# Output projection of a hybrid diffusion step: order of the first two tiles' products, place of the weight remainders, and reciprocals on turned columns

### What does this kernel compute?

```python
o_b = rms_norm(diff_attention(b_q, b_k_all, b_v_all, lam), b_out_gain) * (1.0 - lam_init)
...
mixed = jnp.concatenate([merge_heads(o_a), merge_heads(o_b), merge_heads(o_c)], axis=-1) * jax.nn.silu(u)
y = mixed @ w_out
x_new = x + gate[:, None, :] * rms_norm(y, g_post)
```

### What was edited?

TensorE takes all rounded-weight products of tile 0 and tile 1 first, then the turn of tile 2, then the weight-remainder products of tiles 0 and 1, with a turn behind each. All eight weight remainders are on VectorE, behind the mixing of tile 1 and the squares of tile 2. ScalarE puts the work of tile 1 between the last roundings of weights. The reciprocal is taken of 8 columns: the roots are the same along the 32 rows of a block, so a transpose by blocks of 32x32 puts them in columns, one column of each block is inverted, and a second transpose spreads it again.

```diff
--- before.py
+++ after.py
@@ -1576,6 +1576,8 @@
         bd = sb("b_out", [P, 2, KB, P])
         bsq = sb("b_sq", [P, KB, P])
         bst = sb("b_std", [P, 2, KB, P])
+        b_turned = sb("b_std_turned", [P, KB * P])
+        b_recip = sb("b_recip", [P, KB * P // 32])
         yst = sb("y_stats", [P, 3, T])
         m_hi = sb("mT_hi", [P, 2, KD, P], F32R)
         m_lo = sb("mT_lo", [P, 2, KD, P], F32R)
@@ -1587,19 +1589,13 @@
         def group(t):
             return 0 if t < TS else 1
 
-        BY_VECTOR = (2, 5)
-
         def wait_lo(eng, k):
 
-            if k in BY_VECTOR:
-                eng.wait_ge(s["o_wlo_dve"], BY_VECTOR.index(k) + 1)
-            else:
-                eng.wait_ge(s["o_wlo"], len([j for j in range(k + 1) if j not in BY_VECTOR]))
-
-        def lo_part(eng, k):
-            eng.wait_ge(s["o_whi"], k + 1)
-            eng.tensor_tensor(w_lo[:, k, :], wst[k][:, 0:D_MODEL], w_hi[:, k, :].bitcast(F32),
-                              ALU.subtract).then_inc(s["o_wlo_dve" if k in BY_VECTOR else "o_wlo"], 1)
+            eng.wait_ge(s["o_wlo"], k + 1)
+
+        def lo_part(dve, k):
+            dve.wait_ge(s["o_whi"], k + 1)
+            dve.tensor_tensor(w_lo[:, k, :], wst[k][:, 0:D_MODEL], w_hi[:, k, :].bitcast(F32), ALU.subtract).then_inc(s["o_wlo"], 1)
 
         @block.sync
         def _(sp):
@@ -1659,46 +1655,48 @@
             PARTS = ((m_hi, w_hi), (m_lo, w_hi), (m_hi, w_lo))
             HEADS_A, REST = range(KA), range(KA, KD)
 
-            def first_tile():
-
-                for n, (ks, q) in enumerate(((HEADS_A, 0), (HEADS_A, 1), (REST, 0), (REST, 1), (range(KD), 2))):
-                    if n in (0, 1):
-                        pe.wait_ge(s["o_mhiA" if n == 0 else "o_mloA"], 1)
-                    elif n in (2, 3):
-                        pe.wait_ge(s["o_mhiB" if n == 2 else "o_mloB"], 1)
-                    if n == 4:
+            def rounded_weights(t):
+
+                for n, (ks, q) in enumerate(((HEADS_A, 0), (HEADS_A, 1), (REST, 0), (REST, 1))):
+                    if n == 2 and t == 0:
                         turn(1)
+                    pe.wait_ge(s[("o_mhiA", "o_mloA", "o_mhiB", "o_mloB")[n]], t + 1)
                     for k in ks:
-                        if q == 0:
+                        if q == 0 and t == 0:
                             pe.wait_ge(s["o_whi"], k + 1)
-                        elif q == 2:
-                            wait_lo(pe, k)
                         for c in range(2):
                             cols = slice(c * NB, (c + 1) * NB)
-                            mm = pe.matmul(yp[0][:, cols], PARTS[q][0][:, 0, k, :], PARTS[q][1][:, k, cols],
-                                           start=(n == 0 and k == 0), stop=(n == 4 and k == KD - 1))
+                            pe.matmul(yp[t][:, cols], PARTS[q][0][:, t, k, :], PARTS[q][1][:, k, cols],
+                                      start=(n == 0 and k == 0), stop=False)
+
+            def weights_remainders(t):
+
+                for k in range(KD):
+                    wait_lo(pe, k)
+                    for c in range(2):
+                        cols = slice(c * NB, (c + 1) * NB)
+                        mm = pe.matmul(yp[t][:, cols], m_hi[:, t, k, :], w_lo[:, k, cols], start=False, stop=(k == KD - 1))
                 return mm
 
             turn(0)
-            for t in range(T):
-                if t == 1:
-                    turn(2)
-                    turn(3)
-                if t:
-                    pe.wait_ge(s["o_mloA"], t + 1)
-                    pe.wait_ge(s["o_mloB"], t + 1)
-                if t >= 2:
-                    pe.wait_ge(s["o_y1"], t - 1)
-                if t == 0:
-                    mm = first_tile()
-                for c in range(2 if t else 0):
+            for t in range(2):
+                rounded_weights(t)
+            turn(2)
+            for t in range(2):
+                weights_remainders(t).then_inc(s["o_acc"], 1)
+                turn(3 + t)
+            for t in range(2, T):
+                pe.wait_ge(s["o_mloA"], t + 1)
+                pe.wait_ge(s["o_mloB"], t + 1)
+                pe.wait_ge(s["o_y1"], t - 1)
+                for c in range(2):
                     cols = slice(c * NB, (c + 1) * NB)
                     for k in range(KD):
                         for q, (mm_, ww) in enumerate(PARTS):
                             mm = pe.matmul(yp[t % 2][:, cols], mm_[:, t % 2, k, :], ww[:, k, cols],
                                            start=(k == 0 and q == 0), stop=(k == KD - 1 and q == 2))
                 mm.then_inc(s["o_acc"], 1)
-                if t and t + 3 < T:
+                if t + 3 < T:
                     turn(t + 3)
 
         @block.scalar
@@ -1728,10 +1726,12 @@
             w_split(2)
             w_split(3)
             hi(0, "B")
-            for k in range(4, KD):
-                w_split(k)
+            w_split(4)
             b_std(1)
+            w_split(5)
             hi(1, "A")
+            w_split(6)
+            w_split(7)
             hi(1, "B")
             b_std(2)
             for t in range(T):
@@ -1748,12 +1748,6 @@
                     hi(t + 2, "A")
                     hi(t + 2, "B")
 
-        @block.gpsimd
-        def _(pool):
-            for k in range(KD):
-                if k not in BY_VECTOR:
-                    lo_part(pool, k)
-
         @block.vector
         def _(dve):
             do = Chain(dve, s["o_dve"])
@@ -1774,7 +1768,10 @@
             def mix_b(t):
                 b = t % 2
                 dve.wait_ge(s["o_bstd"], t + 1)
-                do(dve.reciprocal(bst[:, b, :, :], bst[:, b, :, :]))
+                row = bst[:, b, :, :].rearrange("p k t -> p (k t)")
+                do(dve.transpose(b_turned[:, :], row))
+                do(dve.reciprocal(b_recip[:, :], b_turned[:, ::32]))
+                do(dve.transpose(row.rearrange("p (b j) -> p b j", j=32), b_recip[:, :].unsqueeze(2).broadcast_to([P, KB * P // 32, 32])))
                 dve.scalar_tensor_tensor(out=bd[:, b, :, :], in0=bd[:, b, :, :], scalar=per["b_gain"][:, 0:1], in1=bst[:, b, :, :],
                                          op0=ALU.mult, op1=ALU.mult).then_inc(s["o_bn"], 1)
                 dve.wait_ge(s["o_bn"], t + 1)
@@ -1807,13 +1804,13 @@
             mix_b(0)
             lo(0, "B")
             b_diff(1)
-            lo_part(dve, BY_VECTOR[0])
-            lo_part(dve, BY_VECTOR[1])
             mix_a(1)
+            lo(1, "A")
             mix_b(1)
-            lo(1, "A")
             lo(1, "B")
             b_diff(2)
+            for k in range(KD):
+                lo_part(dve, k)
             for t in range(T):
                 if t + 3 < T:
                     b_diff(t + 3)
```

More of the change, by code:

```diff
@@ L1888 @@
            "a_nm", "a_exp", "a_scores", "a_out", "a_rs", "a_hiA", "a_hiB", "a_add", "a_last", "a_sum"]
-        + ["o_mixA", "o_mixB", "o_su0", "o_su1", "o_y", "o_x0", "o_x1", "o_st0", "o_st1", "o_wlo", "o_wlo_dve", "o_w0", "o_w1", "o_w2", "o_w3", "o_w4", "o_w5", "o_w6", "o_w7", "o_gp", "o_mloA", "o_mloB",
+        + ["o_mixA", "o_mixB", "o_su0", "o_su1", "o_y", "o_x0", "o_x1", "o_st0", "o_st1", "o_wlo", "o_w0", "o_w1", "o_w2", "o_w3", "o_w4", "o_w5", "o_w6", "o_w7", "o_gp", "o_mloA", "o_mloB",
            "o_turned", "o_y1", "o_acc", "o_bsq", "o_bn", "o_bss", "o_bstd", "o_mhiA", "o_mhiB", "o_whi", "o_sq", "o_std", "o_dve"]
```

### Where does the old version spend its time?

How to read it: one execution, slowest core, us unless ns; L and a number is a source line. 1 busy time by engine, 2 the same in 40 slices (tenths; PEclk the granted TensorE clock), 3 DMA queues, 4 the chain that set the end, 5 groups by cost and what they waited for, 6 DMA issues and landing times. The chain is left out here.

```text
span 2242.9 us, 30415 instructions
## 1 busy us (share of the span) xinstructions
PE 2035.5 (91%) x11441; PEld 1437.2 (64%) x11441; DVE 1358.6 (61%) x2240; ACT 876.2 (39%) x1844; POOL 955.1 (43%) x518
## 2 busy tenths in 40 slices
PE   3899999879999999979838999997799999999798
PEld 1788988655555555538717889886555555555386
DVE  1777200376887788777408772004867877887774
ACT  1532321544555555442115323115345555554321
POOL 0311210245888788840003113102368887887400
PEclk8999999888999999989969999999899999999899
DMA  7432321110111111033374323211101111000343
GB/s 284 132 108 74 90 76 57 36 46 7 20 20 23 25 20 20 14 110 116 111 270 132 113 74 90 77 51 36 46 7 20 20 31 22 17 19 14 113 124 101
DMA packets 188379, 155.05 MB, mean 69 GB/s; under 512 B 124797, under 2 KB 151873, under 8 KB 186177
## 3 DMA queue, kind: packets, MB, share of 16 engines
q1 hardware_dynamic: 185040, 152.56, 22.7%
q10 hardware_dynamic: 3184, 0.47, 0.1%
HBM read 114.58 MB, written 38.42 MB: 68 GB/s over the span
## 5 line engine op out<-in xcount | busy, mean ns | idle before, releaser
L1236 POOL TENSOR_TENSOR prob_sums<-prob_sums,probs 128x1024 f32<-128x1024 f32 x246 | 587.2, 2387 | 73.0 <-ACT probs L1401 44.6
L1401 ACT ACTIVATE probs<-scores 128x512 f32<-128x512 f32 x672 | 361.0, 603 | 374.2 <-PE scores L1296 159.5
L567 POOL TENSOR_TENSOR w_lo<-w_stage,w_hi 128x512 fp32r<-128x512 f32 (+2 forms) x112 | 132.2, 1212 | 756.9 <-ACT w_hi L477 756.9
L1452 DVE TENSOR_REDUCE neg_max_parts<-work 128x1 f32<-128x512 f32 (+1 forms) x640 | 395.9, 684 | 68.0 <-PE work L1274 62.6
L418 PE MATMUL z_acc<-w_hi,h_hi 128*128 128x512 f32 (+1 forms) x640 | 238.2, 372 | 12.8 <-DVE h_lo L586 10.0
L418 PE MATMUL z_acc<-w_lo,h_hi 128*128 128x512 f32 (+1 forms) x640 | 235.4, 368 | 0.0
L418 PE MATMUL z_acc<-w_hi,h_lo 128*128 128x512 f32 (+1 forms) x640 | 235.2, 367 | 0.0
L675 DVE SCALAR_TENSOR_TENSOR oc<-h_tr,oc 128x512 f32<-128x512 f32 x10 | 6.4, 692 | 329.5 <-ACT oc L525 329.5
L418 PE MATMUL z_acc<-h_hi,w_hi 128*128 128x512 f32 (+1 forms) x480 | 172.5, 359 | 0.0
L418 PE MATMUL z_acc<-h_hi,w_lo 128*128 128x512 f32 (+1 forms) x480 | 172.0, 358 | 0.0
L418 PE MATMUL z_acc<-h_lo,w_hi 128*128 128x512 f32 (+1 forms) x480 | 171.9, 358 | 0.0
(11 more groups left out here) (246 smaller groups left out, 3660.8 us busy)
## 6 DMA issues: line engine op xcount, KB each, us to landing
w_stage<-in_w_in SPq DMA_DIRECT2D x80, 256.0 KB, 3.0
mod_w<-in_w_mod SPq DMA_DIRECT2D x16, 1024.0 KB, 14.2
z_scratch<-z_out SPq DMA_DIRECT2D x60, 256.0 KB, 2.0
cv<-u_scratch SPq DMA_DIRECT2D x20, 512.0 KB, 6.4
mod_w<-in_w_mod SPq DMA_DIRECT2D x16, 512.0 KB, 21.0
u_scratch<-z_out SPq DMA_DIRECT2D x32, 256.0 KB, 2.0
out_y_sample<-y_tiles SPq DMA_DIRECT2D x16, 512.0 KB, 5.1
q_rawA<-z_scratch SPq DMA_DIRECT2D x16, 320.0 KB, 4.2
```

What stands on the lines that cost most here:

```text
L567: pool.tensor_tensor(w_lo[:, n % RING, 0:cols], stage[:, n % STAGES, 0:cols], w_hi[:, n % RING, 0:cols].bitcast(F32), ALU.subtract).then_i ...
L1236: ins = pool.tensor_tensor(a, a, pr[:, n % NPB, :], ALU.add)
L1401: act.activation(pr[:, n % NPB, c * NB:(c + 1) * NB], sc[m % SCORE_BANKS][:, :], ACT.Exp, scale=SCALE[u]).then_inc(s["a_exp"], 1)
L1452: dve.tensor_reduce(dst, src, AX_X, ALU.max, negate=True).then_inc(s["a_wkdve"], 1)
```

### What were the times without the change?

| | |
|---|---|
| time, median of 3 runs | 2248.53 us (2243.86 to 2248.62) |
| profiled execution, its own time | 2244.57 us |
| its span | 2242.9 us |
| PE busy | 2035.5 us (91%) |
| DVE (VectorE) busy | 1358.6 us (61%) |
| ACT (ScalarE) busy | 876.2 us (39%) |
| POOL (GpSimd) busy | 955.1 us (43%) |
| mean granted clock of TensorE | 0.954 |
| output stage of the second layer | from 2098.06 us to the end |
| weight remainder 128x1024 on POOL, x12 | 2.38 to 3.38 us each |
| the same on DVE, x4 | 3.41 to 3.42 us each |
| reciprocal of b_std on DVE, 128x256, x20 | 1.747 us each |

### What was expected?

TensorE was taken to set the end once tile 2 runs, so only tile 2's end counts: an unchanged start plus low clock, 2 us later per layer, less a quicker landing, gave 2251.5 us, range 2244 to 2257.

### What happened to the run time?

About level: a run takes 0.28% more time than it did.

The changed kernel took 2255.0 us (median of 11 runs, 2249.89 to 2261.08), the kernel before in the same series 2248.34 us (11 runs, 2243.86 to 2251.66). The ratio is 1.0028, interval 1.0018 to 1.0038: slower by 4 to 8.5 us.

What follows compares the result with a forecast made beforehand.

Steps and rivals of the forecast that it cites:

- TensorE would finish tiles 0 and 1 about 9 us earlier: Output stage: TensorE fills the remainders' time with rounded-weight products and ends tiles 0 and 1 near 2132, 9 us earlier.
- The eight weight remainders on VectorE: Output stage, behind tile 1's mixing: eight passes at 1.23 us alone, 9.9 us, from about 2116.5 to 2126.5.
- Tile 2's gate load: Output stage: issued behind loads awaiting remainders 6 and 7, at about 2127, some 6 us to land, near 2133.
- VectorE's work from that landing to the squares of tile 4: Before tile 2's products: mixing, activation remainders, finish of tile 0 and squares of tile 4, about 8.2 us.
- 0.6 us for TensorE's sums of them: After VectorE's squares of tile 4: TensorE needs 0.6 us for the sums, so tile 2 starts near 2141.8.
- The low clock in tile 2's products: Tile 2 starts at the low clock after 9 us of TensorE idling; this cost 1.5 us in the earlier first tile.
- The end of tile 2: Output stage, once per layer: tile 2 ends 2 us later, minus what a quicker landing of its gate load gives back.
- a quicker landing: Tile 2's gate load landing in less than some 6 us, giving back part of the 2 us per layer.
- a time within 0.2%: Whole kernel: time within 0.2% of the kernel before, chance 0.55, against 0.17 faster and 0.28 slower.

### Why was the prediction right in its sum and wrong in its verdict?

The main cause of the slower time is one load. SyncE issues the load of tile 2's gate values (`cv<-u_scratch`) only behind four loads that wait for the last weight remainders, and the change puts those remainders last on VectorE. The load then goes out 27.6 us into the output stage instead of 22.3, and VectorE, with all else done, stands idle 7.33 us for it. With only this load issued ahead of those four, the changed kernel took 2237.7 us, 0.9963 of the kernel before (0.9949 to 0.9976), and its VectorE no longer waited; the change as it stands took 2255.0 us, 1.0028 of the kernel before (1.0018 to 1.0038).

- **The forecast that TensorE would finish tiles 0 and 1 about 9 us earlier** was right. It was to be near 2132; it was 2135.9, in a stage that began 4.5 us later, so 9.3 us earlier by the stage's own time. It was worth nothing, as forecast, since tile 2 wasn't ready.
- **The eight weight remainders on VectorE, forecast as 9.9 us from 2116.5 to 2126.5,** took 9.10 us, and ended at 2129.5, in the stage's own time 1.5 us earlier than forecast. In a row they come every 1.14 us; the forecast had taken the 1.23 us of a single pass for each.
- **Tile 2's gate load, to be issued near 2127 and land near 2133,** was issued at 2130.1 and used at 2137.6, or 2125.6 and 2133.1 with the stage's later start taken off. The landing was right by luck, as two errors met: it was issued 1.4 us earlier and took 7.5 us instead of about 6. The 6 us stood for the median of all such loads, 6.4; the same load of the kernel before, issued at 2120.38 and used at 2127.74, had taken 7.4.
- **VectorE's work from that landing to the squares of tile 4, forecast as 8.2 us, and 0.6 us for TensorE's sums of them,** took 7.9 and 1.2: the sums ran at the low clock, 0.50 in that stretch. These squares, which tile 2 doesn't need, hold up its products only because tile 4's turn stands ahead of them in TensorE's program. Tile 2 was complete 4.7 us before its products began; what another place of that turn would give wasn't measured.
- **The low clock in tile 2's products, priced at 1.5 us from the kernel before,** cost 1.0: they took 12.20 us for 11.2.
- **The end of tile 2, forecast 2 us later per layer,** came 2.0 us later in the second layer, 2.2 in the first.
- **The step that failed is what was made of that sum.** Twice 2 us is 4 us; the forecast of 2251.5 us took off 1 us for a quicker landing and called a time within 0.2% the likeliest case. The load wasn't quicker (7.5 us), and the kernel measured slower by 6.7 us in medians, interval 4.0 to 8.5. The two output stages account for 4.3 us, which the interval just holds.
- **The rest, about 2.4 us, isn't explained.** It arises in the second layer ahead of its output stage, where all six kernels measured have the same code. From the end of the first layer's output stage to the start of the second's it took 979.8 us before and 982.0 after, but 978.5, 978.9 and 982.6 in three variants of the changed kernel and 983.9 in a variant of the kernel before, in one execution each. The part up to the first output stage, which has the same code in all six too, took 979.6 to 983.1. By these a difference of 2.4 us can be chance; whether it is wasn't tested.

Two parts of the change gain by the traces, of one execution each. With the full reciprocal put back, tile 2 ended 1.7 us later in the second layer. With six of the eight remainders back on GpSimd and two ahead of tile 1's mixing, it ended 2.7 us later, at 59.2 us of the stage instead of 56.5; the times of that kernel and of the changed one, 2255.8 and 2255.0 us, don't tell them apart. There a VectorE pass of 128x256 took 2.48 us next to a GpSimd pass, and 0.43 alone. The Trainium skill, "SBUF — State Buffer", section "Who interferes with whom", says that a VectorE instruction with two SBUF inputs contends with a GpSimd instruction that reads SBUF, over a port pair that is locked for one of them. The trace agrees: that pass, begun at 2111.55, ended at 2114.03, 0.3 us behind GpSimd's, while the block transposes and the short reciprocal, with one SBUF input each, took 0.45, 0.20 and 0.45 us during a GpSimd pass, as they do alone.

In the kernel before, the place of the load cost nothing. With it issued ahead of the four others and nothing else changed, that kernel measured 1.0002 of its time (0.9989 to 1.0015): tile 1's 48 products, 12.6 us of TensorE, ran behind the squares of tile 3 and covered VectorE's work for tile 2. The new order spends those products earlier, in front of that wait, and so uncovers it.

### What carries over to other kernels?

When products are moved forward to fill a gap, look at what they covered where they stood: the next gap opens there, and the wait at its head may be a load nobody had to place well before. Follow each wait of the engine that issues loads; a load that needs only one free buffer shouldn't stand in the program behind loads that wait for others. Here the early finish of tiles 0 and 1 brought nothing as the change stands; with one line moved, the whole change brought 10 us.

### What did the runs show of the hardware?

- Tile 2's gate load, behind the two residual loads, took 7.51 us from issue to use, and 7.4 in the kernel before, where it stood behind them too; the median of all 20 such loads from issue to landing is 6.4 us before, the shortest 4.1. The Trainium skill, "DMA: Bandwidth & Descriptors", section "Queues, rings and completion order", says that each DMA engine consumes the descriptors of one issuing engine's ring in order. The trace fits this without showing it: SyncE issued two residual loads of 512 KB from 2128.57 on, this one at 2130.08, and it took 1.1 us more than the median.
- A reciprocal of 128x256 takes 1.75 us on VectorE, of 128x8 0.20 us, and a block transpose of 128x256 0.44 us. Two transposes around the short reciprocal make 1.17 us with their waits, against 1.75.
- Eight passes of 128x1024 in a row on VectorE took 9.10 us, one every 1.14 us, though the timeline gives a single one 1.22; beside GpSimd the same pass took 3.4 us.
